# Head norms, gates and turned k and v made during the projections, and the state's part of a recurrence step shifted by half a step

### What does this kernel compute?

```
h = rms_norm(x, norm_attn) @ w_in
q_lat, kv_lat, k_rope, qkv, z, a, b = split(h)
y_mla = softmax attention on up-projected latents, 8 heads
qkv = silu(depthwise_conv(qkv));  q, k = l2_normalize(q), l2_normalize(k)   # 8 heads of 64
g = -exp(a_log) * softplus(a + dt_bias);  beta = sigmoid(b)                 # per direction
o = gated_delta_chunked(q,k,v,g,beta) forward + the same on the flipped sequence
y_gdn = rms_norm(o, gdn_norm) * silu(z)
x = x + concat(y_mla, y_gdn) @ w_out
x = x + (silu(hn @ w_gate) * (hn @ w_up)) @ w_down,  hn = rms_norm(x)
```

```
decay = exp(gc_i - gc_j), i >= j;   m = strict(kb k^T * decay)
T = (I + m)^-1                      # triangular inverse
v_new = T(v*beta) - T(kb*exp(gc)) @ state
o     = (q*exp(gc)) @ state + (q k^T * decay) @ v_new
state = state * g_last + (k*exp(gc_last - gc))^T @ v_new
```

### Which lines change?

**Projections.** POOL squares the activated q and k tiles between its weight subtractions (its `Fori` is unrolled for that), into `SQH` with four slots. PE sums four of them before tile 10 and four before tile 14. ACT takes logarithm and root for q after tile 12, for k after tiles 14 and 15; DVE scales q after its work on tile 13, and k after the latent norms. SiLU of the v tiles moves behind tile 16. The gates are made between tiles 13 and 15; sigmoid becomes an exponential on ACT and an add and a reciprocal on DVE. PE turns the gates after tile 17 and sums them after tile 19. Behind each of the 8 q tiles stands one quarter of the turning of v, then of k.

**After attention.** What is left is the zeroing of `st` and `zero`, the raw products, and the first chunk's matrices. The low parts of the first two w_out tiles go on POOL behind the first `system`.

**Recurrence.** `residue` moves into the last level of the step before, `new_v` to the head of the step, `decays` into levels 1 and 2, `state_add` to level 3, `output` to level 4. `state_add` now waits for the next chunk's `decay_exp`.

```
 # PE, projections
+head_sums(0, 4, 2, SQH)
+with e.Fori(LAT_SUM_AT // 2, PT_V // 2 + 1) as i:
     dense_pair(i, 0, 0)
+head_sums(4, 4, 2, SQH)
+dense_pair(PT_V // 2 + 1, 0, 0)
+dense_pair(PT_Z // 2, 0, 0)
+e.wait_ge(decay_step, it * 5 + 5)
+... 16 pick matmuls from G into bank 6 ...
+dense_pair(PT_Z // 2 + 1, 0, 0)
+e.wait_ge(gt_ready, it * 2 + 1)
+... after0, after1, ones_pair into bank 7 ...
 # PE, behind q tile h
+if h < 4:
+    natural(h, PT_V, 1, vnat_psum)
+else:
+    natural(h - 4, PT_K, 0, knat_psum)
 # POOL, projections
+for b in range(2, W_IN):
+    low_w(b, b % 2, BW)
+    t = b - 3
+    if PT_Q <= t < PT_V:
+        e.wait_ge(silu_ready, it * 12 + (t - PT_Q + 1))
+        if t >= PT_Q + 4:
+            e.wait_ge(head_sum, it * 12 + (t - PT_Q - 3))
+        e.tensor_tensor(SQH[:, t % 4, :], PRJ[:, t, :], PRJ[:, t, :], ALU.mult).then_inc(head_sq, 1)
 # DVE, q and k scaled; in projections before the rotary part
+e.scalar_tensor_tensor(y, y, CH ** -0.5 if q < PAIRS else 1.0, RSH[:, q % 4, :], ALU.mult, ALU.mult)
 # PE, after attention
-natural(PT_V, 1, vnat_psum)
+for i in range(2):
+    raw_products(i)
 for d in range(2):
-    together(decays(d, c9, True))
-e.wait_ge(l2_ready, it * 8 + 8)
-for i in range(NCH):
+    together(decays(d, c9))
+for i in range(2, NCH):
     raw_products(i)
-natural(PT_K, 0, knat_psum)
 for d in range(2):
     together(first_join(d, c9))
+for d in (1, 0):
+    together(residue(d, c9, c10))
 # PE, the loop over chunks
-dec0 = decays(0, next9)
-together(dec0, residue(1, k9, k10))
+for d in (1, 0):
+    together(new_v(d, k9))
 for l in range(1, LEVELS):
-    (l == 4: times_t with state_add(1), output(1); l == 5: with state_add(0), output(0))
-    (behind join: l == 1 residue(0) with decays(1); l == 2, 3 new_v)
+    for d in range(2):
+        times = times_t(d, k5, k8, k9, l)
+        if l < 3:
+            together(times, decays(2 - l, next9, d))
+        elif l == 3:
+            together(times, state_add(1 - d, k9))
+        elif l == 4:
+            together(times, output(1 - d, k9))
+        else:
+            together(times)
+    for d in range(2):
+        joined = join(d, k5, l)
+        if l < LEVELS - 1:
+            together(joined)
+        else:
+            together(joined, residue(1 - d, next9, next10))
 # ACT, step i
+new_v(1, i); new_v(0, i); later_mt(0, i); later_mt(1, i)
+next_t(d, i, 1); decay_exp(1, i + 1); next_t(d, i, 2); decay_exp(0, i + 1)
+next_t(d, i, 3); next_t(d, i, 4); final_t(d, i); first_t(d, i + 1)
 # DVE, step i
+residue(1), residue(0), weigh 1, decayed_k(1), decayed_k(0), weigh 2, decay_matrix(1),
+attention(1), weigh 3, decay_matrix(0), attention(0), weigh 4, state_and_out(1), (0), weigh 5
```

More of the change, by code:

```diff
@@ L868, in _ @@
                     beta_mask(d, 1)
+                for b in range(2):
+                    low_w(B_OUT + b, b, BW)
                 for i in range(NCH):
@@ L1299, in _, with head_sums @@
                         mm.then_inc(lat_sum, 1)
-                with e.Fori(LAT_SUM_AT // 2, W_IN // 2) as i:
-                    dense_pair(i, 0, 0)
+                def head_sums(done, n, b0, squares):
+                    for t in range(n):
+                        e.wait_ge(head_sq, it * 12 + (done + t + 1))
+                        if 4 <= done < 8:
+                            e.wait_ge(head_ln, it * 12 + (done + t - 3))
+                        alone(e)
+                        e.matmul(bank[b0 + t][:, :], c("ones_pair"), squares[:, t, :], start=True, stop=True)\
+                            .then_inc(head_sum, 1)
@@ new lines, in _ @@
+                mm.then_inc(gt_psum, 1)
+                dense_pair(PT_Z // 2 + 1, 0, 0)
+                e.wait_ge(gt_ready, it * 2 + 1)
+                alone(e)
+                half = NCH * PAIRS
+                e.matmul(bank[7][:, 0:half], c("after0"), GT[:, :, 0:PAIRS], start=True, stop=True)
+                e.matmul(bank[7][:, half:2 * half], c("after1"), GT[:, :, PAIRS:], start=True, stop=True)
+                e.matmul(bank[7][:, 2 * half:4 * half], c("ones_pair"), GT[:, :, :], start=True, stop=True)\
+                    .then_inc(gt_psum, 1)
@@ L1543, in new_v @@
                     e.wait_ge(q["tf_ready"], k9 + 1)
-                    if d and not last:
-                        e.wait_ge(q["decay_exp"], k9 + 2)
                     def part(p):
@@ L1558, in state_add @@
                     e.wait_ge(q["kg_ready"], k9 + 1)
+                    if not last:
+                        e.wait_ge(q["decay_exp"], k9 + 2)
                     def part(p):
@@ L1617, in _ @@
                 for d in (1, 0):
-                    together(residue(d, k9, k10, True))
+                    together(new_v(d, k9))
                 for d in (1, 0):
-                    together(new_v(d, k9, True))
-                for d in (1, 0):
-                    together(state_add(d, k9))
+                    together(state_add(d, k9, True))
                     together(output(d, k9))
-                head_sums(8, 4, 2)
+                head_sums(8, 4, 2, SQ8)
                 e.wait_ge(ylo_ready, it * PAIRS + PAIRS + 1)
```

399 lines of the change are left out of this document (194 added, 205 removed).

### What did one profiled run look like?

How to read it: one execution, slowest core, us unless ns; L and a number is a source line. 1 busy time by engine, 2 the same in 40 slices (tenths; PEclk the granted TensorE clock), 3 DMA queues, 4 the chain that set the end, 5 groups by cost and what they waited for, 6 DMA issues and landing times.

```text
span 3564.6 us, 85802 instructions
## 1 busy us (share of the span) xinstructions
PE 3221.5 (90%) x34464; PEld 2499.3 (70%) x34464; DVE 1036.2 (29%) x1948; ACT 1458.4 (41%) x2241; POOL 1570.6 (44%) x1196
## 2 busy tenths in 40 slices
PE   5987989999987887999998788899999878889997
PEld 4735867887863785888785387688788448768875
DVE  1464531000256452000025545100013654410002
ACT  2455534433245443443234544344323454434432
POOL 3414635554431453555543154455454226355543
PEclk8999999999999998999999899899999989999999
DMA  3200012232320001223221000122232100022223
GB/s 118 81 9 14 1 42 77 94 94 86 99 71 7 7 0 48 91 97 94 86 92 53 12 2 0 59 98 96 85 99 91 33 13 1 12 71 95 99 84 99
DMA packets 63010, 215.09 MB, mean 60 GB/s; under 512 B 7424, under 2 KB 7424, under 8 KB 62720
## 3 DMA queue, kind: packets, MB, share of 16 engines
q1 hardware_dynamic: 61808, 211.02, 18.4%
q10 hardware_dynamic: 1040, 2.10, 0.2%
HBM read 208.90 MB, written 4.19 MB: 60 GB/s over the span
## 4 chain that ended last, share of the span: by engine, by line
issue 43%; PE 25%; POOL 21%; DVE 7%; ACT 2%; POOLq 1%; DMA 1%; DVEq 0%; ACTq 0%; SPq 0%
POOL Wlo L716 15%; POOL A_lo L721 3%; PE psum L1516 3%; PE psum L1502 3%; PE psum L1265 2%; PE psum L1370 2%; PE psum L1266 2%; PE psum L1267 2%; PE psum L1519 2%; PE psum L1343 2%; PE psum L1534 2%; DVE stat L1011 1%; POOL H_lo L721 1%; PE psum L1429 1%; PE psum L1359 1%
## 5 line engine op out<-in xcount | busy, mean ns | idle before, releaser
L716 POOL TENSOR_TENSOR Wlo<-Wraw,Whi 128x1024 fp32r<-128x1024 f32 (+2 forms) x400 | 934.6, 2337 | 1052.8 <-ACT Whi L411 1052.8
L1265 PE MATMUL psum<-H_hi,Whi 128*128 128x512 f32 x2304 | 922.8, 401 | 88.8 <-POOL H_lo L721 64.6
L1266 PE MATMUL psum<-H_lo,Whi 128*128 128x512 f32 x2304 | 909.3, 395 | 0.0
L1267 PE MATMUL psum<-H_hi,Wlo 128*128 128x512 f32 x2304 | 909.3, 395 | 0.0
L411 ACT ACTIVATE Whi<-Wraw 128x1024 fp32r<-128x1024 f32 (+2 forms) x400 | 413.0, 1034 | 1207.3 <-PE psum L1267 1193.6
L1265 PEld LDWEIGHTS psum<-H_hi,Whi 128*128 128x128 f32 x2304 | 439.1, 191 | 211.5 <-POOL H_lo L721 91.8
L1267 PEld LDWEIGHTS psum<-H_hi,Wlo 128*128 128x128 f32 x2304 | 440.2, 191 | 93.7
L1266 PEld LDWEIGHTS psum<-H_lo,Whi 128*128 128x128 f32 x2304 | 440.8, 191 | 92.2 <-issue 3.8
L1214 DVE TENSOR_TENSOR tmp<-SG,psum 128x512 f32<-128x512 f32 x88 | 60.5, 688 | 896.0 <-PE psum L1267 896.0
L1265 PE MATMUL psum<-A_hi,Whi 128*128 128x512 f32 x704 | 278.4, 395 | 1.7 <-POOL Wlo L716 0.8
L1267 PE MATMUL psum<-A_hi,Wlo 128*128 128x512 f32 x704 | 276.3, 392 | 0.0
(11 more groups left out here) (183 smaller groups left out, 4718.6 us busy)
## 6 DMA issues: line engine op xcount, KB each, us to landing
Wraw<-w_gu SPq DMA_DIRECT2D x176, 512.0 KB, 3.3
Wraw<-w_in SPq DMA_DIRECT2D x80, 512.0 KB, 3.3
Wraw<-w_down SPq DMA_DIRECT2D x64, 448.0 KB, 3.3
Wraw<-w_out SPq DMA_DIRECT2D x32, 512.0 KB, 3.3
Wraw<-w_down SPq DMA_DIRECT2D x32, 512.0 KB, 3.5
Wraw<-w_q SPq DMA_DIRECT2D x8, 512.0 KB, 3.3
out<-tmp SPq DMA_DIRECT2D x16, 256.0 KB, 2.1
X<-xT SPq DMA_DIRECT2D x1, 2048.0 KB, 11.7
```

Source lines behind the costliest of these rows:

```text
L716: e.tensor_tensor(Wlo[:, slot, 0:width], Wraw[:, slot, 0:width], Whi[:, slot, 0:width].bitcast(F32), ALU.subtract).then_inc(w_lo, 1)
L1265: e.matmul(out_, w[0], a[0], start=first, stop=False)
L1266: e.matmul(out_, w[0], a[1], start=False, stop=False)
L1267: return e.matmul(out_, w[1], a[0], start=False, stop=last)
```

### How fast was the old version?

| | us |
|---|---|
| median of 3 runs (lowest, highest) | 3564.38 (3557.3, 3568.11) |
| profiled execution, its own time | 3566.49 |
| its span, first to last instruction | 3564.6 |
| PE busy | 3221.5, 90% |
| POOL busy | 1570.6, 44% |
| ACT busy | 1458.4, 41% |
| DVE busy | 1036.2, 29% |

### Did it help?

Run time went down by 1.6%.

The changed kernel takes 3506.31 us (median of 4, 3499.92 to 3508.93) beside 3565.32 of the kernel before (median of 4): ratio 0.9835, 95% interval 0.9814 to 0.9857. It is 59 us faster; the forecast was 3461, and 3505 the end of its range. The profiled execution took 3508.82 us, its span is 3507.0.

What follows compares the result with a forecast made beforehand. PE bounds the projections, an all-engine chain the prologue, a PE-DVE-PE-ACT loop each step. Per pass -29.3 - 0.5 + 9.5 - 5.6 = -25.9, in all -103.6: 3463 us profiled, 3461 beside the median; range 3428 to 3505.

Steps and rivals of the forecast that it cites:

- The prologue: Attention's end to first join: 42.3 to about 13 us, two chains ending together, -29.3 us a pass.
- the upper bound of 20: Prologue's high bound, 20 us, if PE's clock stands at half during the raw products.
- The projections: Projections and q tiles: added matmuls cost about +9.5 us a pass, +7.5 of it up to tile 20.
- The k scalings held by POOL: Projections: four DVE scalings might each wait for a POOL subtraction, up to 4 x 2.4 us; in a rival of chance 0.17.
- The recurrence: about -0.7 us a step: Steady step of the loop: 16.91 to 16.2 us by summing five levels; eight steps give -5.6 us a pass.
- The wait of level 3 for `grow`: Recurrence level 3: second `times_t` starts some 0.3 us late behind ACT's `decay_exp(0)`, level set at 3.1.
- Level 4: Fourth level of a recurrence step: carries both outputs, set at 2.95 us.
- The last level: Recurrence: loses a `state_add` and an output, takes `residue` beside its join, 0.6 less: 3.6 us.
- the pair's 1.2: Ahead of the loop: two residues no join covers, charged 1.2 us and no wait.
- 22.23 us minus 16.91: First step against a steady one: slack in which w_out's low parts on POOL cost nothing.
- the recurrence does not get shorter: Recurrence: steps of 16.9 to 17.4 us, time 3483 to 3499; chance 0.18.
- Slower than before by the state's loop: Recurrence: state's loop across the step's border bounds the step; at 20 us a step 3585 us; chance 0.05.

Runs made afterwards that it cites:

- exp_early: Changed kernel with ACT's exponentials of direction 0 ahead of its copies for level 3 instead of behind them: 3495.88 us, ratio 0.9822.
- c_l2: Kernel of exp_early with, at level 2 alone, PE's waits for decay sums, vn and mtb ahead of the one for t_ready: 3486.21 us, ratio 0.9801.
- c_spread: Kernel of c_l2 with the first half of direction 1's output product moved from level 4 into level 3's second product: 3483.74 us, ratio 0.9796.
- wout_late: Changed kernel with the first two w_out tiles split in steps 4 and 6 of the loop, not ahead of it: 3502.87 us, ratio 0.9853.
- old_loop: Changed kernel with the previous kernel's recurrence loop put back on PE, ACT, DVE and POOL, short prologue kept: 3495.72 us, ratio 0.9834.
- c_h: Kernel of c_g1 with w_out's first two tiles split in steps 4 and 6: 3487.45 us, ratio 0.9787.
- c_g1: Kernel of c_l2 with the two residues before the loop placed ahead of PE's wait for the last evicted raw product: 3479.88 us, ratio 0.9784.
- lean: Changed kernel making only one matmul of eight in six of the eight raw products, so part of the result is left out: 3490.58 us, ratio 0.9810.
- c_f1: Kernel of c_l2 with the two new_v at the loop's head interleaved, direction 1's decay sums wholly beside level 1's second product: 3490.70 us, ratio 0.9803.
- c_g2: Kernel of c_g1 with direction 1's new_v moved from the step's head to beside direction 1's first join: 3493.02 us, ratio 0.9816.
- cold_two: Changed kernel with the first two rounds of PE's loop over the eight steps written out in a row: 3546.98 us, ratio 0.9976.

### Why was the prediction wrong?

- **The prologue: right.** 12.46 us against 13, ended by the chains named: POOL's two `system` and PE with DVE's evictions. The granted clock was 1.00, so the upper bound of 20 did not come in.
- **The projections: right.** Three latent sums and four head sums in a row put 11.47 us between two tiles' copies (103.69 and 115.16) where 8.05 were: 3.4 more for four sums, as reckoned. The last input tile's copy stands 6.4 us later than before (169.26 against 162.81, forecast 7.5), and the q tiles then come 2.67 apart (forecast 2.7). The last product of attention starts 8.2 us later (284.63 against 276.41, forecast 9.5). The first input tile's copy already stands 1.15 earlier (76.49 against 77.64); from there the part grew by 9.4 in pass 1 and 8.8 on the mean of four.
- **The k scalings held by POOL: did not happen.** Four take 2.48 us (0.62 each) while POOL is idle. Of the q scalings two meet a subtraction and take 2.80 together, off PE's path, and the rotary addition takes 2.75 beside a subtraction of 2.72 as before. The rule of the Trainium skill ("SBUF — State Buffer", "Who interferes with whom") agrees with all three.

```profile
137.53 2.80 DVE L977 SCALAR_TENSOR_TENSOR PRJ<-PRJ,RSH 128x512 f32<-128x512 f32 x2 [0.60 <-ACT RSH L436]
...
163.63 2.48 DVE L977 SCALAR_TENSOR_TENSOR PRJ<-PRJ,RSH 128x512 f32<-128x512 f32 x4
...
170.91 2.75 DVE L1030 TENSOR_TENSOR tmp<-tmp 32x512 f32<-32x512 f32 x1
```

- **"The recurrence: about -0.7 us a step": the step that failed,** in two ways.
  - *The steady step*, 17.48 instead of 16.2. The wait of level 3 for `grow` was named, but set at 0.3; it costs 0.44 (exp_early). At level 2 PE's product starts 0.39 behind ACT's copy, 0.25 of it because three more waits and a register operation stand behind the one met last (c_l2); the forecast took such a start as free. Without both the step is 16.82, as the old order. The remaining 0.6 was never there. Level 4 was set at 2.95 and is 3.35: it has both outputs, 64 records beside the 32 of `times_t`, and 16 records cost 0.3 where the product beside them is full (c_spread). The last level was set 0.4 too low. PE is busy for 15.8 of c_l2's 16.8 us; 16.2 would have left 0.4 for ten handovers between PE, DVE and ACT in a step, and beside the 15.23 of the earlier trace rows 1.0. The forecast named the 1.7 us of idle time in a rival, but did not put its sum of 16.2 beside PE's own busy time.
  - *The first step*, 26.70 instead of 21.50. The forecast gave it no term but the pair's 1.2 and the 0.7 of every step: it took "22.23 us minus 16.91" for slack that stays as it is and can take in more work. For w_out's low parts that came out (wout_late: at most 0.5), but the surplus is no fixed slack. In the old first step it was mostly PE waiting for its own program, 4.4 us of unnamed waits, and it depends on what stands ahead: the short prologue alone, with the old loop behind it, makes the step 26.74 (old_loop). By the table (its parts, rounded, add to 5.3) 3.4 of the 5.2 us are PE's longer busy time (the residue pair, about 1.3, and matmuls at half the clock), 0.7 more unnamed waits, 1.2 waits for `tt`, `grow` and POOL that the new order added; the mean clock fell from 0.98 to 0.89. What the clock costs can be seen in c_l2, some 2.7 us of busy time: at 1.00 in pass 2 PE is busy for 17.56 and the step is 24.88, at 0.88 in the other three it is busy for 20.2 to 20.4 and the step 27.3 to 28.5. old_loop has the same length without the pair and without the last of these, through more unnamed waits, so the shares shift with the code, while the length does not.
- **The rival "the recurrence does not get shorter"** came nearest, with 3483 to 3499 at steps of 16.9 to 17.4; the step lay 0.1 beyond it. No case held a longer first step, and that puts the time at 3506. The range was wide enough for the loss in the steady steps (3499 at 17.4), not for both.
- **Slower than before by the state's loop:** did not come; the waits of PE in a steady step that have a releaser are for ACT alone.

What stays open: why the granted clock falls in all four first steps of the changed kernel and of c_h, in two of c_g1's and in one of the kernel before. In the changed kernel it falls behind a cluster of stalls. Its windows:

```profile
303.60:306.00 2.40, 1.07 (x49) 0.93 (x49) 0.00 (x0) 0.77 (x2) 1.97 (x3) 1.00 0.77 241
306.00:308.70 2.70, 2.16 (x90) 1.81 (x81) 1.18 (x3) 1.57 (x4) 0.15 (x1) 1.00 0.41 153
308.70:311.00 2.30, 0.76 (x30) 0.68 (x34) 0.00 (x0) 0.34 (x1) 1.93 (x3) 0.96 0.00 0
311.00:314.00 3.00, 2.51 (x95) 2.35 (x91) 1.18 (x3) 0.81 (x3) 0.67 (x2) 0.50 0.02 5
```

PE was busy for 1.07 of 2.40 and 0.76 of 2.30 us, and then had half the clock, 1.2 GHz, for 3 us. In pass 1 of the kernel before stalls of 1.35 and 1.61 us, some 4.4 apart, left it at 1.00. No run moved the stalls alone. Open too is how much of lean's gain is the number of instructions. Also open is whether the pairs of quadrants (row half and column half of PE's array that a product uses) decide which products are free beside which: c_f1 fits it, c_g2 hid it behind another wait.

### What carries over to other kernels?

Before a stage in front of a loop is cut, look at the first round of that loop: if it is longer than the others by waits without a releaser, and packets of its instruction queue start 2 to 3 us before these end, PE is waiting for its own code, and the round will not stay as it is when the code ahead of it changes. Instructions that fit into idle time ahead of the loop are worth moving there (c_g1: a pair of 1.2 us gave 1.4 to 3.7 a pass). A gain of this size is not to be read from one profiled execution of each kernel: the first steps of c_g1 and c_h, with the same PE code, differ by 1.5 us. A forecast made level by level should be put beside the engine's busy time plus its handovers before it is believed. A new wait on an engine that still has idle time ahead of it (ACT's exponentials) is cured by order, not by removing work.

### What did the runs show of the hardware that was not expected?

- A step of some 1340 PE records that is run for the first time brings five or six packets, up to 0.10 MB, on the instruction queue q8 and takes 20.7 to 23.6 us, where a later one takes 17.5 and brings one or none (cold_two). PE's waits without a releaser of over 0.9 us end 2.2 to 2.9 us behind the start of a q8 packet, in 69 of 69 cases. Waiting 3.8 or 15 us ahead of it helps alike: 24.46 and 24.36.
- 32 records of 64x64 products from one half of the rows to the other half of the columns take 1.15 us, in a row or interleaved. A level keeps its 2.79 us with 32 records of `state_add`, which stay within the halves, beside its `times_t`; the next 16 cost 0.30.
- Three waits and a register operation behind the wait that is met last cost 0.25 us at level 2; moved ahead of it at level 1 they cost 0.18 more instead.
